# Retention output of three heads turned by VectorE in SBUF, its hi and lo parts made two halves later

## Chip, cores, metric

One core of a Trainium2 chip runs the whole block in one launch. The metric is the device time of an execution in microseconds. Engines: TensorE (PE), VectorE (DVE), ScalarE (ACT), GpSimd (POOL) and SyncE (SP, which issues the loads).

## The reference

One layer on x of 256 tokens x 2048 features in float32:

```
x = x + 0.5 * swiglu(rms_norm(x, norm_ffn1_w), gate1, up1, down1)   # hidden width 5632
p = rms_norm(x, norm_mix_w) @ w_in                                  # 5376 columns
A = sliding-window attention with sinks, 16 heads of 64             # 1024 columns
ro = multiscale_retention(rq, rk, rv)                               # 4 heads of 256
ro = (ro - mean(ro)) * rsqrt(var(ro) + EPS) * ret_gn_w              # per head and token
R = silu(r_g) * ro                                                  # 1024 columns
x = x + concat(A, R) @ w_out
x = x + 0.5 * swiglu(rms_norm(x, norm_ffn2_w), gate2, up2, down2)
out = rms_norm(x, norm_final_w)
```

The change lies between the normalised R of a head and its product with w_out.

## The kernel before, in words

**Products in three passes.** Every large product runs in the type fp32r on split operands. ScalarE copies raw weights into w_hi (L692), VectorE makes w_lo = raw - w_hi (L918), and TensorE adds three products per tile: hi x hi, hi x lo, lo x hi (L376 to L378). The activations are split in the same way. The unit of work is a half: 256 rows of a weight by 512 columns, that is 2 row tiles x 2 token tiles x 3 = 12 products. `half(g, k, ...)` waits for lo_ready of its half, and its last product increments half_used.

**Order.** All engines follow a written-out order of halves. `position(g, k)` on ScalarE and VectorE splits the half that lies LEAD = 4 ahead: ScalarE waits until half k has been used, since the buffers w_hi and w_lo hold four halves; VectorE follows it. Each engine works its queue strictly in order, so whatever stands in front of a `position` delays that split. SP loads 1 MB (two halves) at a time into four raw slots, and waits for lo_ready of the halves that lay in the slot (L286).

**Output projection, halves q = 0 to 31** (L631 to L656 on TensorE, L849 to L883 on ScalarE, L1203 to L1245 on VectorE). Halves 0 to 15 multiply the attention half of w_out, four halves per 512 output columns, and the four retention heads are computed between them, head hd in halves 4 hd to 4 hd + 3. Halves 16 to 31 use the retention output. The steps of head hd:

- after half 4 hd + 2, TensorE: retention_scores (L599), into the PSUM bank B_UP; queries and keys of the heads 0 to 2 were turned earlier by VectorE, those of head 3 are turned by TensorE (retention_start, L570) behind half 12;
- q = 4 hd + 2, VectorE: scores times decay (L1222), into SBUF;
- after half 4 hd + 3, TensorE: retention_out (L609), waits for that product;
- q = 4 hd + 3, VectorE: add of the output columns into x (L1033), bn_stats (L1227), bn_aggr (L1230), then y_raw = (out - mean) * gate (L1237);
- GpSimd: variance + EPS to the power -1/2 (L1310, L1312);
- q = 4 hd + 4, ScalarE: y = y_raw * that factor, two activations of 128x256 into the buffer att (L875), behind the split and the Silu of the next head's gate (L867);
- after half 4 hd + 5, TensorE: retention_turn (L613), four transposes of 128x128 through the identity into B_UP (issued at L405, called at L617);
- q = 4 hd + 5, ahead of that position's split: ScalarE makes the hi part, xT_hi = turned * gn_w, two activations (L854), and VectorE the lo part, two instructions (L1208).

retention_scores of the next head waits for that lo part (L589), since it overwrites B_UP. y of the next head waits until the turn has read att (L873). At q = 12 VectorE also copies the turned keys of head 3 (L1218).

`turn_head` (L1113) and `turn_probs` (L1106) are VectorE turns of earlier stages: `dve.transpose` on 32 partitions turns blocks of 32x32 in one instruction, so 16 instructions make a full turn of 128 partitions. kT_all holds the keys of the attention heads, 1024 elements per partition, and has no reader once the attention is done.

Of the kernel before, what the change touches and what calls it, by code (L numbers as in the profile page):

```python
# [20 lines left out]
P = 128  # L21
D = 2048
SEQ = 256
# [14 lines left out]
RH = 4  # L38
# [17 lines left out]
FFN1, MIX, FFN2, FINAL = range(4)  # L56
PAIRS = KT // 2
HEAD_TURN = {5: (0, 3), 12: (3, 7), 13: (7, 11), 14: (11, 14), 15: (14, 16)}
LATE = 2
SQ = 32  # L60
TURNED = 8
# [21 lines left out]
ACT = mybir.ActivationFunctionType  # L83
# [6 lines left out]
def build(nc, x_d, xT_d, g1, u1, d1, w_in, sinks_d, gn_d, w_out, g2, u2, d2, fw_d, ident_d, cos_d, sin_d,  # L90
          decay_d, out_d):
    ffn_w = [(g1, u1, d1), (g2, u2, d2)]
    with ExitStack() as ctx:
# [3 lines left out]
        def sem(name):  # L97
            return ctx.enter_context(nc.semaphore(name))
# [4 lines left out]
        gn_w = sb("gn_w", [P, 8])  # L103
# [23 lines left out]
        xT_hi = sb("xT_hi", [P, KT, SEQ], F32R)  # L127
        xT_lo = sb("xT_lo", [P, KT, SEQ], F32R)
# [17 lines left out]
        kT_all = sb("kT_all", [P, KV, T, 2, P])  # L146
        v_all = sb("v_all", [P, KV, T, 2, HD])
        kT = sb("kT", [P, T, 2, P])
        v = sb("v", [P, T, 2, HD])
# [14 lines left out]
        scores = probsT[:, 0, 0:3 * P]  # L164
        y_raw = probsT[:, 1, :].rearrange("p (t c) -> p t c", t=T)
        y = att

        head = proj[:].rearrange("p t c -> p (t c)")
        norms_raw = head[:, 0:3 * KT]
# [3 lines left out]
        ps = ctx.enter_context(nc.psum_tensor("ps", [P, 8, W], F32))  # L173
        B_GATE, B_UP, B_DOWN = 0, 2, 4
# [69 lines left out]
        y_raw_ready = sem("y_raw_ready")  # L244
        y_ready = sem("y_ready")
        y_turned = sem("y_turned")
        retT_hi_ready = sem("retT_hi_ready")
        retT_lo_ready = sem("retT_lo_ready")
        last_done = sem("last_done")
# [117 lines left out]
        def _(pe):  # L367
# [213 lines left out]
            def retention_scores(hd):  # L581

                if hd < RH - 1:
                    pe.wait_ge(head_turned, hd + 1)
                else:
                    pe.wait_ge(rqT_ready, 1)
                    pe.wait_ge(rkT_ready, 1)
                if hd:
                    pe.wait_ge(retT_lo_ready, hd)  # L589
                for m in range(T):  # L590
                    out = ps[:, B_UP, 2 * P * m:2 * P * m + SEQ - m * P].rearrange("p (t c) -> p t c", c=P)
                    for dt in range(2):
                        if hd < RH - 1:
                            keys = turned_head(hd)[:, m, RD + dt * P:RD + (dt + 1) * P]
                            queries = turned_head(hd)[:, m:T, dt * P:(dt + 1) * P]
                        else:
                            keys = rkT[:, dt, m * P:(m + 1) * P]
                            queries = rqT[:, dt, m * P:SEQ].rearrange("p (t c) -> p t c", c=P)
                        mm = pe.matmul(out, keys, queries, start=dt == 0, stop=dt == 1)  # L599
                mm.then_inc(scores_done, 1)  # L600
# [12 lines left out]
            def retention_turn(hd):  # L613
                pe.wait_ge(y_ready, hd + 1)
                for k2 in range(2):
                    for t in range(T):
                        mm = turn(B_UP, k2 * SEQ + t * P, y[:, t, k2 * P:(k2 + 1) * P])  # L617
                mm.then_inc(y_turned, 1)
# [12 lines left out]
            for q in range(32):  # L631
                n, k = q // 4 % ND, q % 4
                if q < 16:
                    if n == 0:
                        pe.wait_ge(attT_lo_ready, 1 + k + 1)
                    if n >= 2 and k == 0:
                        pe.wait_ge(x_added, X_OUT + n - 1)
                    half(G_OUT, q, attT_hi, attT_lo, 2 * k, B_DOWN + 2 * (n % 2), k == 0, k == 3)
                else:
                    if n == 0:  # L640
                        pe.wait_ge(retT_lo_ready, k + 1)
                    if k == 0:
                        pe.wait_ge(x_added, X_OUT + 4 + n - 1)
                    half(G_OUT, q, xT_hi, xT_lo, 8 + 2 * k, B_DOWN + 2 * (n % 2), k == 0, k == 3)
                if q < 16:
                    if k == 0 and n == RH - 1:
                        retention_start(n)
                    if k == 2:
                        retention_scores(n)
                    if k == 3:  # L650
                        retention_out(n)
                if q % 4 == 1 and 5 <= q <= 17:
                    retention_turn(q // 4 - 1)
                if q == 26:
                    for p in (2, 3):
                        turn_x(FFN2, p)  # L656
# [4 lines left out]
        def _(act):  # L661
# [185 lines left out]
                position(G_OUT - 1, k, W_LAST if k < 8 - LEAD else W)  # L847
            proj_out(NI - 1, B_GATE, W_LAST)
            for q in range(32):  # L849
                if q % 4 == 1 and 5 <= q <= 17:  # L850
                    hd = q // 4 - 1
                    act.wait_ge(y_turned, hd + 1)
                    for k2 in range(2):
                        a = act.activation(xT_hi[:, 8 + 2 * hd + k2, :], ps[:, B_UP, k2 * SEQ:(k2 + 1) * SEQ],  # L854
                                           ACT.Copy, scale=gn_w[:, 2 * hd + k2:2 * hd + k2 + 1])
                    a.then_inc(retT_hi_ready, 1)
                position(G_OUT, q)
                if q % 4 == 0 and q < 16:
                    hd = q // 4
                    if hd == RH - 1:  # L860
                        act.wait_ge(rqk_turned, 1)
                        act.activation(rqT.rearrange("p k s -> p (k s)"), ps[:, B_GATE, :],
                                       ACT.Copy).then_inc(rqT_ready, 1)
                    gate = proj[:, :, R_G + hd * RD:R_G + (hd + 1) * RD]
                    if hd == 0:
                        act.wait_ge(proj_ready, 2 + NI)
                    act.activation(gate, gate, ACT.Silu).then_inc(gate_ready, 1)  # L867
                if q % 4 == 0 and 4 <= q <= 16:
                    hd = q // 4 - 1
                    act.wait_ge(gn_ready, hd + 1)  # L870
                    act.wait_ge(y_raw_ready, T * (hd + 1))
                    if hd:
                        act.wait_ge(y_turned, hd)  # L873
                    for t in range(T):
                        a = act.activation(y[:, t, :], y_raw[:, t, :], ACT.Copy, scale=gn_rstd[:, hd, t:t + 1])  # L875
                    a.then_inc(y_ready, 1)
                if q == 22:
                    squares(FFN2, 0)
                if q in (27, 29):
                    for p in range(2):  # L880
                        xT(FFN2, q - 27 + p)
                if q == 26:
                    squares(FFN2, 1)  # L883
# [28 lines left out]
        def _(dve):  # L912
# [99 lines left out]
            def turn_first_x(p0, p1):  # L1012

                if p0 == 0:
                    dve.wait_ge(x_added, X_OUT + 4 + 1)
                    dve.wait_ge(rqT_ready, 1)
                    dve.wait_ge(rkT_ready, 1)
                for piece in range(p0, p1):
                    dst, src = piece // 4, piece % 4
                    out = ps[dst * SQ:(dst + 1) * SQ, 0:2, :].rearrange(  # L1020
                        "p b (j t c) -> p t (b j) c", j=2, t=T)[:, :, :, src * SQ:(src + 1) * SQ]
                    blocks = x[src * SQ:(src + 1) * SQ, :, 0:W].rearrange(
                        "p t (k c) -> p t k c", k=4)[:, :, :, dst * SQ:(dst + 1) * SQ]
                    m = dve.transpose(out, blocks)
                if p1 == 16:
                    m.then_inc(first_x_turned, 1)

            def add(g, k, n, scale):

# [96 lines left out]
            def in_pair(i, j=None):  # L1126
                for k in range(16):
# [47 lines left out]
                    if k == 11:  # L1175
                        m.then_inc(probsT_ready, 1)
                    if k in HEAD_TURN and j > 0:
                        turn_head(j - 1, *HEAD_TURN[k])
# [22 lines left out]
            for k in range(8):  # L1201
                position(G_OUT - 1, k, W_LAST if k < 8 - LEAD else W)
            for q in range(32):  # L1203
                if q % 4 == 1 and 5 <= q <= 17:
                    hd = q // 4 - 1
                    dve.wait_ge(retT_hi_ready, hd + 1)
                    for k2 in range(2):
                        a = dve.scalar_tensor_tensor(  # L1208
                            out=xT_lo[:, 8 + 2 * hd + k2, :], in0=ps[:, B_UP, k2 * SEQ:(k2 + 1) * SEQ],
                            scalar=gn_w[:, 2 * hd + k2:2 * hd + k2 + 1], in1=f32(xT_hi[:, 8 + 2 * hd + k2, :]),  # L1210
                            op0=ALU.mult, op1=ALU.subtract)
                    a.then_inc(retT_lo_ready, 1)
# [6 lines left out]
                if q % 4 == 2 and q < 16:  # L1219
                    hd = q // 4  # L1220
                    dve.wait_ge(scores_done, hd + 1)
                    dve.tensor_tensor(scores, ps[:, B_UP, 0:3 * P], decay[:, hd, :], ALU.mult).then_inc(scores_ready, 1)  # L1222
                if q % 4 == 3 and q < 16:
                    hd = q // 4
                    dve.wait_ge(ret_done, hd + 1)
# [175 lines left out]
```

## Time and profile before

| | |
|---|---|
| Median of 3 runs | 1801.34 us (1801.06 to 1801.75) |
| Profiled execution | 1801.74 us |
| its span in the profile | 1799.8 us |
| Granted TensorE clock, mean | 0.999 |
| TensorE products busy | 1790.2 us (99%) |
| TensorE weight loads busy | 1480.1 us (82%) |
| VectorE busy | 1247.9 us (69%) |
| ScalarE busy | 817.7 us (45%) |
| GpSimd busy | 61.0 us (3%) |
| HBM | 192 GB/s over the span |

In the profile PE are products, PEld TensorE's weight loads, which overlap the products. Busy times are sums over instructions; an instruction's record can overlap that of its successor, so steps are read from start to start. L12 is line 12 of the kernel.

### The profile page before, as it was taken

What the parts mean: (1) busy time and instruction counts of PE and PEld (TensorE: products, weight loads), DVE (VectorE), ACT (ScalarE), POOL (GpSimd) and SP (SyncE); (2) the same over time, 40 slices, a digit from 0 to 9 for tenths busy, and PEclk for the clock granted to TensorE, in tenths of its full rate; (3) what the DMA queues carried; (4) which work ended last, traced back from release to release, by engine and by line L of the source; (5) the groups of instructions that cost most, each with busy time, mean ns of one, the idle gap of its engine ahead of it and who ended that gap; (6) DMA issues with size and microseconds to landing.
All of it is one profiled execution on the core that took longest, in us unless ns stands there. A gap on an engine that the chain in (4) does not pass through costs nothing.

```text
span 1799.8 us, 22433 instructions
## 1 busy us (share of the span) xinstructions
PE 1790.2 (99%) x8132; PEld 1480.1 (82%) x8132; DVE 1247.9 (69%) x1559; ACT 817.7 (45%) x983; POOL 61.0 (3%) x60
## 2 busy tenths in 40 slices
PE   9999999999999999999999999999999999999998
PEld 7888888888888888888888888888888888888886
DVE  6676676676676678667888675676676667667668
ACT  6434444443444444555555445443443443444444
POOL 0000000000000000002222000000000000000000
PEclk9999999999999999999999999999999999999999
DMA  9655565565556555555546456556556555655652
GB/s 380 206 187 190 198 194 187 192 200 191 188 195 199 187 188 200 172 188 173 177 163 210 141 187 210 187 192 199 192 187 197 197 188 188 200 195 186 191 201 98
DMA packets 175583, 346.56 MB, mean 193 GB/s; under 512 B 5952, under 2 KB 8640, under 8 KB 175424
## 3 DMA queue, kind: packets, MB, share of 16 engines
q1 hardware_dynamic: 174976, 345.35, 58.0%
q10 hardware_dynamic: 576, 0.81, 0.1%
q8 instruction: 18, 0.29, 0.1%
q14 instruction: 13, 0.11, 0.0%
HBM read 344.04 MB, written 2.10 MB: 192 GB/s over the span
## 4 chain that ended last, share of the span: by engine, by line
PE 98%; DMA 0%; ACT 0%; issue 0%; DVE 0%; SPq 0%; POOLq 0%; POOL 0%; DVEq 0%; ACTq 0%
PE ps L376 32%; PE ps L378 32%; PE ps L377 32%; PE ps L405 1%; DMA raw<-in_g 0%; PE ps L609 0%; PE ps L599 0%; PE ps L514 0%; PE ps L527 0%; ACT w_hi L669 0%; PE ps L482 0%; PE ps L481 0%; PE ps L480 0%; SPq L332 0%; ACT xT_hi L676 0%
## 5 line engine op out<-in xcount | busy, mean ns | idle before, releaser
L918 DVE TENSOR_TENSOR w_lo<-raw,w_hi 128x1024 fp32r<-128x1024 f32 x644 | 798.5, 1242 | 511.9 <-ACT w_hi L692 510.1
L692 ACT ACTIVATE w_hi<-raw 128x1024 fp32r<-128x1024 f32 x644 | 681.1, 1058 | 948.1 <-PE ps L378 941.1
L376 PE MATMUL ps<-w_hi,xT_hi 128*128 128x512 f32 (+1 forms) x1808 | 703.4, 389 | 0.2 <-DVE xT_lo L951 0.2
L377 PE MATMUL ps<-w_lo,xT_hi 128*128 128x512 f32 (+1 forms) x1808 | 700.9, 388 | 0.0
L378 PE MATMUL ps<-w_hi,xT_lo 128*128 128x512 f32 (+1 forms) x1808 | 700.9, 388 | 0.0
L376 PEld LDWEIGHTS ps<-w_hi,xT_hi 128*128 128x128 f32 x1808 | 339.6, 188 | 70.6 <-DVE xT_lo L951 0.9
L378 PEld LDWEIGHTS ps<-w_hi,xT_lo 128*128 128x128 f32 x1808 | 339.7, 188 | 69.6
L377 PEld LDWEIGHTS ps<-w_lo,xT_hi 128*128 128x128 f32 x1808 | 339.7, 188 | 68.6
L378 PE MATMUL ps<-w_hi,hT_lo 128*128 128x512 f32 x640 | 249.2, 389 | 0.0
L376 PE MATMUL ps<-w_hi,hT_hi 128*128 128x512 f32 x640 | 249.2, 389 | 0.0
L377 PE MATMUL ps<-w_lo,hT_hi 128*128 128x512 f32 x640 | 249.2, 389 | 0.0
L981 DVE STREAM_TRANSPOSE ps<-h 32x256 f32<-32x256 f32 x352 | 160.5, 456 | 7.8
L378 PEld LDWEIGHTS ps<-w_hi,hT_lo 128*128 128x128 f32 x640 | 120.2, 188 | 24.9
L376 PEld LDWEIGHTS ps<-w_hi,hT_hi 128*128 128x128 f32 x640 | 120.2, 188 | 24.9
L377 PEld LDWEIGHTS ps<-w_lo,hT_hi 128*128 128x128 f32 x640 | 120.2, 188 | 24.9
L1033 DVE SCALAR_TENSOR_TENSOR x<-ps,x 128x512 f32<-128x512 f32 x188 | 120.4, 682 | 0.1
L1268 POOL TENSOR_TENSOR rstd<-ms_eps,minus_half 128x2 f32<-128x2 f32 (+1 forms) x5 | 3.2, 640 | 1498.4 <-DVE ms_eps L961 1498.4
L376 PE MATMUL ps<-w_hi,attT_hi 128*128 128x512 f32 x112 | 45.3, 404 | 0.0
L378 PE MATMUL ps<-w_hi,attT_lo 128*128 128x512 f32 x112 | 43.8, 391 | 0.0
L377 PE MATMUL ps<-w_lo,attT_hi 128*128 128x512 f32 x112 | 43.7, 390 | 0.0
L971 DVE SCALAR_TENSOR_TENSOR h<-ps,rstd,sg 128x512 f32<-128x512 f32 x44 | 30.9, 743 | 0.0
L1109 DVE STREAM_TRANSPOSE probsT<-probs 32x256 f32<-32x256 f32 x64 | 27.9, 436 | 1.1
(116 smaller groups left out, 531.6 us busy)
## 6 DMA issues: line engine op xcount, KB each, us to landing
raw<-in_u SPq DMA_DIRECT2D x88, 1024.0 KB, 5.1
raw<-in_d SPq DMA_DIRECT2D x88, 1024.0 KB, 4.9
raw<-in_g SPq DMA_DIRECT2D x85, 1024.0 KB, 5.1
raw<-in_w_in SPq DMA_DIRECT2D x40, 1024.0 KB, 4.9
raw<-in_w_out SPq DMA_DIRECT2D x16, 1024.0 KB, 5.0
raw<-in_g SPq DMA_DIRECT2D x4, 512.0 KB, 8.1
x<-in_x SPq DMA_DIRECT2D x4, 512.0 KB, 12.9
raw<-in_w_in SPq DMA_DIRECT2D x4, 512.0 KB, 3.6
```

The lines of the kernel that those rows point to most:

```text
L376: pe.matmul(out, xh, wh, start=first and j == 0, stop=False)
L377: pe.matmul(out, xh, wl, start=False, stop=False)
L378: mm = pe.matmul(out, xl, wh, start=False, stop=last and j == 1)
L405: return pe.transpose(ps[0:src.shape[1], bank, col:col + P], src, ident[:])
L692: act.activation(w_hi[:, k % LEAD, :, 0:width], words[:, :, 0:width], ACT.Copy).then_inc(hi_ready, 1)
L918: dve.tensor_tensor(w_lo[:, k % LEAD, :, 0:width], words[:, :, 0:width], f32(w_hi[:, k % LEAD, :, 0:width]), ALU.subtract).then_inc(lo_rea ...
L971: dve.scalar_tensor_tensor(out=h[:, t, :], in0=ps[:, B_UP + t, :], scalar=rstd[:, (FFN1, FFN2)[f], t:t + 1], in1=sg[:, t, :], op0=ALU.mult ...
L981: return dve.transpose(out, blocks)
L1033: a = dve.scalar_tensor_tensor(out=xb, in0=ps[:, B_DOWN + 2 * (n % 2) + t, :], scalar=scale, in1=xb, op0=ALU.mult, op1=ALU.add)
L1109: m = dve.transpose(probsT_of[d * SQ:(d + 1) * SQ, :, c * SQ:(c + 1) * SQ], probs_of[c * SQ:(c + 1) * SQ, :, d * SQ:(d + 1) * SQ])
L1268: pool.tensor_tensor(rstd[:, norm, t0:t1], ms_eps[:, norm, t0:t1], minus_half[:, t0:t1], ALU.pow).then_inc(rstd_ready, 1)
```

## The change

For the heads 0 to 2 TensorE turns nothing. VectorE turns y with 16 instructions into the first 512 elements of kT_all (yT): six at the end of its work of q = 4 hd + 4, six at q = 4 hd + 5, four at q = 4 hd + 6 (there behind the decay product). ScalarE and VectorE make the hi and lo parts from yT at q = 7, 11 and 15, ahead of those positions' splits, in place of q = 5, 9 and 13. Head 3 stays as it was: TensorE turns it behind half 17. The wait of retention_scores on the lo part goes. y of a head waits until VectorE has turned the head before.

```diff
+TURN_Y = {0: (0, 6), 1: (6, 12), 2: (12, 16)}
...
+        yT = kT_all[:].rearrange("p g t v c -> p (g t v c)")[:, 0:2 * SEQ].rearrange("p (k s) -> p k s", k=2)
...
-                if hd:
-                    pe.wait_ge(retT_lo_ready, hd)
...
-                if q % 4 == 1 and 5 <= q <= 17:
-                    retention_turn(q // 4 - 1)
+                if q == 4 * RH + 1:
+                    retention_turn(RH - 1)
...
             for q in range(32):
-                if q % 4 == 1 and 5 <= q <= 17:
+                if q in (7, 11, 15, 17):
                     hd = q // 4 - 1
-                    act.wait_ge(y_turned, hd + 1)
+                    if hd < RH - 1:
+                        act.wait_ge(yT_ready, hd + 1)
+                    else:
+                        act.wait_ge(y_turned, 1)
                     for k2 in range(2):
-                        a = act.activation(xT_hi[:, 8 + 2 * hd + k2, :], ps[:, B_UP, k2 * SEQ:(k2 + 1) * SEQ],
-                                           ACT.Copy, scale=gn_w[:, 2 * hd + k2:2 * hd + k2 + 1])
+                        turned = yT[:, k2, :] if hd < RH - 1 else ps[:, B_UP, k2 * SEQ:(k2 + 1) * SEQ]
+                        a = act.activation(xT_hi[:, 8 + 2 * hd + k2, :], turned, ACT.Copy, scale=gn_w[:, 2 * hd + k2:2 * hd + k2 + 1])
...
                     if hd:
-                        act.wait_ge(y_turned, hd)
+                        act.wait_ge(yT_ready, hd)
...
+            def turn_y(hd, p0, p1):
+
+                if p0 == 0:
+                    dve.wait_ge(y_ready, hd + 1)
+                for piece in range(p0, p1):
+                    dst, src = piece // 4, piece % 4
+                    out = yT.rearrange("p k (t c) -> p t k c", c=P)
+                    blocks = y[:].rearrange("p t (k c) -> p t k c", c=P)
+                    m = dve.transpose(out[dst * SQ:(dst + 1) * SQ, :, :, src * SQ:(src + 1) * SQ],
+                                      blocks[src * SQ:(src + 1) * SQ, :, :, dst * SQ:(dst + 1) * SQ])
+                if p1 == 16:
+                    m.then_inc(yT_ready, 1)
...
-                if q % 4 == 1 and 5 <= q <= 17:
+                if q in (7, 11, 15, 17):
                     hd = q // 4 - 1
                     dve.wait_ge(retT_hi_ready, hd + 1)
                     for k2 in range(2):
                         a = dve.scalar_tensor_tensor(
-                            out=xT_lo[:, 8 + 2 * hd + k2, :], in0=ps[:, B_UP, k2 * SEQ:(k2 + 1) * SEQ],
+                            out=xT_lo[:, 8 + 2 * hd + k2, :],
+                            in0=yT[:, k2, :] if hd < RH - 1 else ps[:, B_UP, k2 * SEQ:(k2 + 1) * SEQ],
...
+                if q < 16 and q >= 4 and q % 4 in TURN_Y:
+                    turn_y(q // 4 - 1, *TURN_Y[q % 4])
```

## Rows read from the trace of the kernel before

**Rows 1.** The page: shares of the chain that ended last, by engine

```profile
PE 98%; DMA 0%; ACT 0%; issue 0%; DVE 0%; SPq 0%; POOLq 0%; POOL 0%; DVEq 0%; ACTq 0%
```

**Rows 2.** What TensorE waited for: in total, times, longest us

```profile
PE ps L376 <- DVE xT_lo L951: 0.2, 1, 0.2
```

**Rows 3.** One round: length, busy of PE, PEld, DVE, ACT, POOL, granted clock, DMA

```profile
990.00:1004.00 14.00, 14.00 (x67) 11.67 (x66) 9.11 (x15) 6.25 (x10) 0.93 (x2) 1.00 0.45 150
```

**Rows 4.** Timeline of TensorE: start us, length us, engine, line, operands, count

```profile
996.60 1.46 PE L609 MATMUL ps<-proj,probsT 128*128 128x256 f32 x6
997.70 0.58 PE L376 MATMUL ps<-w_hi,attT_hi 128*128 128x512 f32 x1
...
1003.36 0.60 PE L405 MATMUL ps<-ident,att 128*128 128x128 f32 x4
1003.71 0.48 PE L376 MATMUL ps<-w_hi,attT_hi 128*128 128x512 f32 x1
1004.03 0.40 PE L377 MATMUL ps<-w_lo,attT_hi 128*128 128x512 f32 x1
1004.26 0.39 PE L378 MATMUL ps<-w_hi,attT_lo 128*128 128x512 f32 x1
...
1010.62 1.46 PE L609 MATMUL ps<-proj,probsT 128*128 128x256 f32 x6
...
1025.57 1.46 PE L609 MATMUL ps<-proj,probsT 128*128 128x256 f32 x6
...
1032.33 0.60 PE L405 MATMUL ps<-ident,att 128*128 128x128 f32 x4
```

**Rows 5.** VectorE's turns: group (count, busy, mean ns), then timeline around one four

```profile
L1109 DVE STREAM_TRANSPOSE probsT<-probs 32x256 f32<-32x256 f32 x64 | 27.9, 436 | 1.1
...
940.79 1.23 DVE L918 TENSOR_TENSOR w_lo<-raw,w_hi 128x1024 fp32r<-128x1024 f32 x1
942.05 1.78 DVE L1109 STREAM_TRANSPOSE probsT<-probs 32x256 f32<-32x256 f32 x4
943.85 1.23 DVE L918 TENSOR_TENSOR w_lo<-raw,w_hi 128x1024 fp32r<-128x1024 f32 x1
```

**Rows 6.** VectorE copies of two widths: group, busy us, mean ns

```profile
L1141 DVE COPY kT_all<-ps 64x256 f32<-64x256 f32 x2 | 0.8, 406 | 0.0
...
L1142 DVE COPY kT_all<-ps 64x128 f32<-64x128 f32 x2 | 0.5, 272 | 0.0
```

**Rows 7.** Timeline of VectorE in the output projection

```profile
997.88 1.23 DVE L918 TENSOR_TENSOR w_lo<-raw,w_hi 128x1024 fp32r<-128x1024 f32 x1 [2.38 <-ACT w_hi L692]
999.02 1.28 DVE L1033 SCALAR_TENSOR_TENSOR x<-ps,x 128x512 f32<-128x512 f32 x2
1000.22 0.75 DVE L1227 BATCH_NORM_STATS2 stats<-ps 128x6 f32<-128x256 f32 x2
...
1001.29 0.88 DVE L1237 SCALAR_TENSOR_TENSOR probsT<-ps,mv,proj 128x256 f32<-128x256 f32 x2
1002.09 1.22 DVE L918 TENSOR_TENSOR w_lo<-raw,w_hi 128x1024 fp32r<-128x1024 f32 x1
...
1029.20 0.75 DVE L1227 BATCH_NORM_STATS2 stats<-ps 128x6 f32<-128x256 f32 x2
```

**Rows 8.** Timeline of ScalarE in the output projection

```profile
988.27 0.89 ACT L875 ACTIVATE att<-probsT,gn_rstd 128x256 f32<-128x256 f32 x2
...
1003.99 0.84 ACT L854 ACTIVATE xT_hi<-ps,gn_w 128x256 fp32r<-128x256 f32 x2 [0.76 <-PE ps L405]
1004.72 1.06 ACT L692 ACTIVATE w_hi<-raw 128x1024 fp32r<-128x1024 f32 x1
...
1031.30 0.91 ACT L875 ACTIVATE att<-probsT,gn_rstd 128x256 f32<-128x256 f32 x2 [0.43 <-POOL gn_rstd L1312]
```

**Rows 9.** Timeline of VectorE, then TensorE, at head 0's product

```profile
981.84 0.55 DVE L1222 TENSOR_TENSOR probsT<-ps,decay 128x384 f32<-128x384 f32 x1
...
983.65 0.58 PE L376 MATMUL ps<-w_hi,attT_hi 128*128 128x512 f32 x1
```

More of the change, by code:

```diff
@@ L246, in build @@
         y_turned = sem("y_turned")
+        yT_ready = sem("yT_ready")
         retT_hi_ready = sem("retT_hi_ready")
```

## The prediction, made before the changed kernel was built

> **What bounds the kernel now.** I began with the page: the chain that ended last is 98% TensorE [rows 1]. The list of what TensorE waited for is next: behind a wait at the start it has nothing over 0.2 us in the whole span [rows 2]. So every instruction taken off TensorE should pay in full, and every wait put on it should cost in full. The timelines of the output projection (961 to 1040 us) say what is there. TensorE is busy for all of the 14.0 us of one head's round [rows 3], and the four turns of one head stand between two halves of twelve products [rows 4]. VectorE is busy for 9.1 us of them; the rest it waits for ScalarE's splits, which wait for TensorE. Two hand-overs run the other way. TensorE's retention_out cannot start before VectorE's decay product (L1222), and TensorE's turn of the last head (L617) cannot start before the chain bn_stats, y_raw, GpSimd's power, ScalarE's y (L875).
>
> **Removed: twelve TensorE turns.** The turns begin at 1003.36 and the next half at 1003.71, 0.35 us later. That half's first step is 0.32 us (1003.71 to 1004.03) where products of the timeline otherwise follow each other in 0.23 [rows 4]. So a head's turns cost 0.35 + 0.09, rounded up to 0.45 us. Three heads: 1.35 us off. That is all the change can give. The removed wait on retT_lo_ready gives nothing: TensorE's list has no wait for xT_lo of L1208.
>
> **Added: 48 VectorE turns of 32x128.** The trace has none of this shape. Its SBUF-to-SBUF turns are 32x256, 436 ns each [rows 5]. A copy of 256 elements takes 406 ns and one of 128 takes 272 [rows 6], so half the elements save 134 ns and leave the fixed part: 436 - 134 = 302 ns. Turns in a row do not overlap: four of them begin 1.80 us before the next split (942.05 to 943.85; other fours 1.78 to 1.80), 0.448 us each, 12 ns over their duration. So 0.302 + 0.012 = 0.315 us per turn (rounded up), 5.04 us per head, 1.89 for six and 1.26 for four. The bounds are half of the 448 ns, 0.224, and the whole, 0.448. I take 0.315, since the copies of the same two widths show how a VectorE instruction shrinks. The split in front of a turn also costs 1.26 us to the turn's start, where it costs 1.14 to other work [rows 5, 7].
>
> The rule that speaks against this price is the Trainium skill's table in VectorE: DVE Perf Modes, section "The TRN2 errata — SBUF-src ops pay a fixed extra latency per instruction": 58 cycles plus one per element at 0.96 GHz, an estimate of 194 ns for 128 elements. By the same table our turn of 256 would take 327 ns, and the row says 436, so the trace disagrees, and I keep the row.
>
> **Moved: the parts hi and lo.** ScalarE and VectorE now make them at q = 7, 11, 15, behind yT_ready, ahead of their splits of halves 11, 15, 19. ScalarE waits there with the weight split queued behind it; VectorE then waits for ScalarE. From the last turn, hi takes 0.03 + 0.90 us (two activations from SBUF as L875's pair), and the next w_lo starts 0.95 us after xT_lo: ScalarE's w_hi begins 0.79 after hi's start (0.90 less the overlap of 0.11 between 1003.99 + 0.84 and 1004.72), takes 1.06, and hands over in 0.03, which is 1.88, or 0.95 behind 0.93 [rows 8]. The source in SBUF or PSUM makes no difference for VectorE that these rows show. The change moves no DMA issue. SP's loads wait on lo_ready; those splits come some 2 to 3 us later, but lo of half 11 is then ready near 1000.2 us, before TensorE needs it (half 11 began after 1006.5). That covers both.
>
> **The schedule, in steps between starts.** VectorE's first turn of head 0 starts when y is there: 988.27 + 0.89 + 0.03 = 989.19 [rows 8]. Then 1.89, split 9 with 1.26, 1.89, split 10 with 1.14: the decay product of head 1 starts at 995.37. TensorE can go on 0.55 + 0.16 after such a start (981.84 + 0.55 = 982.39 against 983.65 less the unheld step of 1.10, 996.60 to 997.70 [rows 4, 9]), at 996.08. Without its turns it is there at 996.60 - 0.45 = 996.15. The slack of head 1 is used up to nothing.
>
> From this decay to the next VectorE now does: decay 0.58, four turns 1.26, wait for hi 0.93, xT_lo 0.95, split 1.14, two adds 1.20, bn_stats and bn_aggr 1.07, y_raw 0.80 and split 1.14 (y arrives 1031.30 + 0.91 + 0.03 - 1029.20 = 3.04 us after bn_stats, 0.03 after that split), six turns 1.89, split 1.26, six turns 1.89, split 1.14 [rows 5, 7, 8]. That is 15.28 us. TensorE's round is 1010.62 - 996.60 - 0.45 = 13.57 us. **VectorE becomes the bound of these rounds.**
> - Head 2: decay at 995.37 + 15.28 = 1010.65, product at 1011.36; TensorE is there at 996.15 + 13.57 = 1009.72. Stall 1.64.
> - Head 3: one more copy, L1218, 0.70 (an estimate: the copy of 256 elements takes 0.41 us and one of 128 takes 0.27, so 512 take some 0.68 [rows 6]): decay at 1026.63, product at 1027.34; TensorE (1025.57 - 1010.62 - 0.45 = 14.50 later) at 1025.86. Stall 1.48.
> - Turn of head 3: bn_stats comes 0.58 + 1.26 + 0.93 + 0.95 + 1.14 + 1.20 = 6.06 after that decay, at 1032.69, and the turn 3.13 after bn_stats (1032.33 - 1029.20 [rows 4, 7]): 1035.82. TensorE is there 6.76 after the product (1032.33 - 1025.57), at 1034.10. Stall 1.72.
>
> Stalls 4.84, saved 1.35: **+3.5 us**. In the schedule the turn moves from 1032.33 to 1035.82. Behind it VectorE has idle time again, and nothing is carried on. The profiled execution took 1801.74 us (span 1799.8), 0.40 above the median of the runs; so 1805.2 for a profile and 1804.8 for the median. A measurement can tell this kernel from no change at about 0.2%, 3.6 us, so the forecast lies just inside. Each 0.01 us on a turn moves the sum by 0.48.
>
> **The rivals.**
> - *The turns are short, and the change is faster.* At 0.224 us a turn (the lower bound) VectorE's round is 13.8, and decays keep up; only the last turn waits, 0.7, net -0.7: 1800.7. For it: other VectorE instructions start 0.09 before their predecessor ends (split 1.23 us long, adds 1.14 later [rows 7]). Against it: the turns of the trace do not overlap [rows 5]. It decides below 0.242 us, where stalls and saving balance. By the Trainium skill's errata table, with 0.194 + 0.012, it would be -1.3. The Trainium skill also has a rule on overlap, VectorE: DVE Perf Modes, section "Two Vector instructions with no wait between them": an instruction whose start quadrant differs from its predecessor's is held until that has finished. By that rule all 48 are held but the first of a head; the trace agrees with 1.26 against 1.14 us.
> - *A turn costs as one of 256*, 0.448 us, if a strided turn has a fixed price: the round grows by 2.1 us, stalls reach head 1 too, +9.9: 1811.2. The copies speak against it [rows 6].
> - *A wait that I do not see takes more*: TensorE restarting after a real stall. No stall of TensorE over 0.2 us is in the trace behind the start [rows 2]. Should each of three restarts cost a further 0.3 to 1 us (a pair of products to four of them), the sum is +4.4 to +6.5: 1805.7 to 1807.8.
> - *Nothing binds*: all of VectorE's added work falls into its idle time, -1.35: 1800.0. 9.1 + 5.0 us already fill 14.1 of a round that would have to shrink to 13.6 [rows 3], before any hand-over. It is the end of the first rival and shares its chance.
>
> **How the numbers follow.** My case, turns of 0.28 to 0.35 us with three stalls, has 0.78 and its own range +1.8 to +5.2 (1803.1 to 1806.5); 0.36 of that lies above 3.6 us and 0.42 below. The faster rivals have 0.12; they cannot reach 0.2%, since 1.35 us are all there is, and they count as within. The dear turn has 0.05, the dear restarts 0.05, both slower. Slower 0.46, within 0.53, faster 0.01. The range goes down to 1802.0 (a turn of 0.254, a slice of the first rival) and up to 1807.2 (a turn of 0.35 and some dear restarts); left out are the bulk of the faster rivals and the dear turn, under 2 in 10.
>
> **What would show it.** In the changed profile: 48 turns of 32x128 at about 302 ns; TensorE idle before L609 (released by the decay product) about 1.6 and 1.5 us in heads 2 and 3, hardly at all in head 1; TensorE idle before its only turns of att, about 1.7 us, released by L875's y; ScalarE waiting 4 to 6 us for the turned output at q = 7, 11, 15; ScalarE no longer waiting for TensorE's turns but once. It is wrong if L609 shows no idle time, if the turns take 0.22 or 0.45 us, or if TensorE waits for w_lo.

## The result, and the profile after

| | before | changed |
|---|---|---|
| Median | 1801.07 us (18 runs, 1800.79 to 1802.45) | 1804.60 us (18 runs, 1804.26 to 1805.03) |
| Ratio, 95% interval | | 1.0018 (1.0012 to 1.0025) |
| Span of the profiled execution | 1799.8 us | 1803.0 us |
| Granted TensorE clock, mean | 0.999 | 0.999 |

The changed kernel is 3.5 us slower; 3.5 was forecast. The whole interval of the ratio lies above 1, so the slowdown is measured. The ratio itself lies inside the 0.2% that the prediction called no change, and its interval reaches past that on the slow side only.

The page of the changed kernel first: the busy times, and the shares of the chain that ended last, by engine and by line.

```profile
PE 1789.1 (99%) x8120; PEld 1477.5 (82%) x8120; DVE 1262.1 (70%) x1607; ACT 818.1 (45%) x983; POOL 61.0 (3%) x60
...
PE 96%; DVE 2%; ACT 1%; issue 0%; DMA 0%; SPq 0%; POOL 0%; POOLq 0%; DVEq 0%; ACTq 0%
PE ps L379 31%; PE ps L381 31%; PE ps L380 31%; DVE w_lo L922 1%; DVE kT_all L1040 1%; PE ps L408 0%; DMA raw<-in_g 0%; ACT w_hi L693 0%; PE ps L517 0%; PE ps L530 0%; DVE x L1050 0%; ACT w_hi L670 0%; DVE stats L1247 0%; PE ps L485 0%; ACT att L879 0%
```

TensorE has 12 instructions and about 1 us less to do, and its share of the chain falls from 98% [rows 1] to 96%: VectorE with 2% and ScalarE with 1% are now on it, with the lines of the splits (L922), the new turns (L1040) and y (L879). Next, what TensorE waited for in the whole span (total, times, longest, us).

```profile
PE ps L610 <- DVE probsT L1240: 2.6, 2, 1.5
PE ps L408 <- ACT att L879: 1.6, 1, 1.6
PE ps L624 <- DVE junk L1203: 1.4, 1, 1.4
```

L624 is the wait at the start that was there before. The others are new: two stalls before retention_out (L610), released by the decay product, and one before the turn of head 3 (L408), released by y. Where [rows 2] had nothing over 0.2 us behind the start, here stand 4.2. The timeline of TensorE has each in place; in brackets is the idle time before a row.

```profile
995.82 1.46 PE L610 MATMUL ps<-proj,probsT 128*128 128x256 f32 x6
996.93 0.58 PE L379 MATMUL ps<-w_hi,attT_hi 128*128 128x512 f32 x1
...
1005.30 1.47 PE L600 MATMUL ps<-proj 128*128 128x256 f32 x8
...
1009.15 0.39 PE L381 MATMUL ps<-w_hi,attT_lo 128*128 128x512 f32 x1
1011.06 1.56 PE L610 MATMUL ps<-proj,probsT 128*128 128x256 f32 x6 [1.51 <-DVE probsT L1240]
1012.27 0.58 PE L379 MATMUL ps<-w_hi,attT_hi 128*128 128x512 f32 x1
...
1021.57 1.47 PE L600 MATMUL ps<-probs 128*128 128x256 f32 x8
...
1026.94 1.56 PE L610 MATMUL ps<-proj,probsT 128*128 128x256 f32 x6 [1.12 <-DVE probsT L1240]
1028.15 0.58 PE L379 MATMUL ps<-w_hi,xT_hi 128*128 128x512 f32 x1
...
1035.51 0.66 PE L408 MATMUL ps<-ident,att 128*128 128x128 f32 x4 [1.55 <-ACT att L879]
1035.92 0.48 PE L379 MATMUL ps<-w_hi,xT_hi 128*128 128x512 f32 x1
```

These rows answer to [rows 4]. Head 1's product is not held: half 8 follows it by 1.11 us as before. From the scores to the product, an unheld round takes 4.08 us (1006.54 to 1010.62 in the kernel before; 1005.30 + 4.08 = 1009.38 here), but half 12 begins at 1012.27, which less the unheld 1.10 is 1011.17: a stall of 1.79 us. In the same way head 3's is 1027.05 for 1025.65, 1.40 us, and its turn 1035.57 (1035.92 less 0.35) for 1027.05 + 6.76 = 1033.81, 1.76 us. The sum is 4.95 us. It is more than the 4.2 of the list, because the list counts idle time only from the end of the last record, and an instruction that is not held starts before that end.

The timeline of VectorE, from the decay product of head 1 to that of head 2, and the copy in front of head 2's turns:

```profile
995.09 0.55 DVE L1240 TENSOR_TENSOR probsT<-ps,decay 128x384 f32<-128x384 f32 x1
995.67 1.26 DVE L1040 STREAM_TRANSPOSE kT_all<-att 32x128 f32<-32x128 f32 x4
997.91 0.88 DVE L1225 SCALAR_TENSOR_TENSOR xT_lo<-kT_all,gn_w,xT_hi 128x256 fp32r<-128x256 f32 x2 [0.98 <-ACT xT_hi L859]
998.86 1.23 DVE L922 TENSOR_TENSOR w_lo<-raw,w_hi 128x1024 fp32r<-128x1024 f32 x1
1000.00 1.28 DVE L1050 SCALAR_TENSOR_TENSOR x<-ps,x 128x512 f32<-128x512 f32 x2
1001.20 0.75 DVE L1247 BATCH_NORM_STATS2 stats<-ps 128x6 f32<-128x256 f32 x2
...
1003.07 1.22 DVE L922 TENSOR_TENSOR w_lo<-raw,w_hi 128x1024 fp32r<-128x1024 f32 x1
1004.26 1.87 DVE L1040 STREAM_TRANSPOSE kT_all<-att 32x128 f32<-32x128 f32 x6
1006.15 1.23 DVE L922 TENSOR_TENSOR w_lo<-raw,w_hi 128x1024 fp32r<-128x1024 f32 x1
1007.40 1.89 DVE L1040 STREAM_TRANSPOSE kT_all<-att 32x128 f32<-32x128 f32 x6
1009.31 1.23 DVE L922 TENSOR_TENSOR w_lo<-raw,w_hi 128x1024 fp32r<-128x1024 f32 x1
1010.45 0.55 DVE L1240 TENSOR_TENSOR probsT<-ps,decay 128x384 f32<-128x384 f32 x1
...
1019.55 0.69 DVE L1236 COPY probs<-ps 128x512 f32<-128x512 f32 x1
1020.15 1.86 DVE L1040 STREAM_TRANSPOSE kT_all<-att 32x128 f32<-32x128 f32 x6
```

This is [rows 7] with the new work in it. From decay to decay are 15.36 us (995.09 to 1010.45), and 15.89 to the next (1026.34), where TensorE would need 13.6 and 14.5. Only one gap is left in the round, the 0.98 us before xT_lo at 997.91, in which VectorE waits for ScalarE's hi part. The group of the new turns, and the busy times by engine of three stretches of 14 us (as [rows 3]):

```profile
L1040 DVE STREAM_TRANSPOSE kT_all<-att 32x128 f32<-32x128 f32 x48 | 14.5, 303 | 0.8
```

```profile
990.00:1004.00 14.00, 14.00 (x66) 11.65 (x65) 12.62 (x28) 5.46 (x9) 0.94 (x2) 1.00 0.39 136
1004.00:1018.00 14.00, 12.48 (x62) 10.22 (x61) 12.59 (x30) 6.16 (x9) 0.30 (x2) 1.00 0.35 118
1018.00:1032.00 14.00, 12.88 (x60) 10.49 (x59) 12.69 (x28) 5.51 (x8) 0.62 (x1) 1.00 0.33 122
```

A turn takes 303 ns. VectorE is busy for 12.6 us of 14 in every stretch, and TensorE, which had 14.0, for 12.5 and 12.9 in the second and third.

### The profile page after: what moved, and what is told of

It reads as the page before. It is cut to its first block, busy times and chain, and to the rows that moved or that the text cites. A ratio compares the mean times of both kernels' runs of the same rounds, so it can differ in the third digit from the quotient of the medians.

```text
span 1803.0 us, 22455 instructions
## 1 busy us (share of the span) xinstructions
PE 1789.1 (99%) x8120; PEld 1477.5 (82%) x8120; DVE 1262.1 (70%) x1607; ACT 818.1 (45%) x983; POOL 61.0 (3%) x60
## 4 chain that ended last, share of the span: by engine, by line
PE 96%; DVE 2%; ACT 1%; issue 0%; DMA 0%; SPq 0%; POOL 0%; POOLq 0%; DVEq 0%; ACTq 0%
PE ps L379 31%; PE ps L381 31%; PE ps L380 31%; DVE w_lo L922 1%; DVE kT_all L1040 1%; PE ps L408 0%; DMA raw<-in_g 0%; ACT w_hi L693 0%; PE ps L517 0%; PE ps L530 0%; DVE x L1050 0%; ACT w_hi L670 0%; DVE stats L1247 0%; PE ps L485 0%; ACT att L879 0%
## 5 line engine op out<-in xcount | busy, mean ns | idle before, releaser
L922 DVE TENSOR_TENSOR w_lo<-raw,w_hi 128x1024 fp32r<-128x1024 f32 x644 | 798.2, 1241 | 502.6 <-ACT w_hi L693 500.6
## 6 DMA issues: line engine op xcount, KB each, us to landing
x<-in_x SPq DMA_DIRECT2D x4, 512.0 KB, 12.9
```

The lines of the kernel that those rows point to most:

```text
L922: dve.tensor_tensor(w_lo[:, k % LEAD, :, 0:width], words[:, :, 0:width], f32(w_hi[:, k % LEAD, :, 0:width]), ALU.subtract).then_inc(lo_rea ...
```

## The experiments

Ten kernels, with 11 runs each, stand against 21 or 33 runs of the kernel before on the same chip. The effects are at most 1.6 us, near the spread of the runs (1800.8 to 1802.5 us for the kernel before), and the interval of each ratio reaches some 0.0009 to either side: by the medians alone none of the ten is told apart from no change. So a second measure stands beside the median, and the readings below rest on it and on the rows: a stretch inside the profile, from the first product of half 4 (983.65 us in the kernel before) to TensorE's first turn of x for the next norm (1057.31), 73.66 us. All that the change touches lies in it. In the changed kernel it is 983.34 to 1060.51, 77.17 us: +3.51. It comes from one profile of each kernel. The control e8 shows 0.01 us by it, and the two measures differ by up to 0.4 us.

| Kernel | median, us | before, same chip | difference | stretch, us | against before | forecast of theory A |
|---|---|---|---|---|---|---|
| e1, one head | 1802.25 | 1801.21 | +1.04 | 982.73 to 1057.65 | +1.26 | +1.2 to +1.3 |
| e2, half of the turns | 1799.64 | 1801.21 | -1.57 | 982.97 to 1055.35 | -1.28 | -1.1 |
| e3, one turn per head | 1799.65 | 1801.21 | -1.56 | 983.04 to 1055.26 | -1.44 | -1.35 |
| e4, parts behind | 1800.59 | 1801.21 | -0.62 | 984.10 to 1057.40 | -0.36 | -0.1 |
| e5, stats first | 1802.67 | 1801.49 | +1.18 | 983.12 to 1058.33 | +1.55 | +1.6 |
| e6, reordered | 1800.36 | 1801.49 | -1.13 | 982.87 to 1055.46 | -1.07 | -0.9 |
| e7, two heads | 1800.22 | 1801.49 | -1.27 | 984.05 to 1056.75 | -0.96 | -0.9 |
| e8, before with stats first | 1801.74 | 1801.49 | +0.25 | 983.90 to 1057.57 | +0.01 | 0 |
| e9, lo part sooner | 1799.59 | 1801.13 | -1.54 | 982.92 to 1055.13 | -1.45 | -1.4 |
| e10, turns added | 1801.89 | 1801.13 | +0.76 | 983.06 to 1057.50 | +0.78 | +0.9 |

Theory A is the prediction's: what VectorE does in program order comes too late for two hand-overs to TensorE. The rivals are named with the runs.

### e1: one head

```diff
-                if q == 4 * RH + 1:
-                    retention_turn(RH - 1)
+                if q % 4 == 1 and 4 * BY_DVE + 5 <= q <= 17:     # BY_DVE = 1
+                    retention_turn(q // 4 - 1)
...
-                if q in (7, 11, 15, 17):
+                if q in PART_Q:              # PART_Q = (7, 9, 13, 17)
...
-                if q < 16 and q >= 4 and q % 4 in TURN_Y:
+                if 4 <= q < 4 * BY_DVE + 4 and q % 4 in TURN_Y:
```

> Only head 0 is turned by VectorE; heads 1 to 3 by TensorE as before. Theory A (VectorE's own work in program order is late): head 0's turns push bn_stats of head 1 back by 1.2 us (1001.43 for 1000.22), y of head 1 has no slack before TensorE's turn, so TensorE idles some 1.7 us there and nowhere else: +1.2 to +1.3 us against the kernel before, in spite of 0.45 saved. Rival B (the cost needs VectorE overfilled for three rounds; one head's 5 us vanish in its idle time): -0.45 us, no idle time on TensorE.

The only new stall of TensorE, from its timeline:

```profile
1003.63 0.66 PE L410 MATMUL ps<-ident,att 128*128 128x128 f32 x4 [1.51 <-ACT att L885]
```

It stands before the turn of head 1, released by y, as theory A has it; rival B falls. One head's 5 us of VectorE work would fit in the idle time of its round, yet the run is slower by 1.3 us with 0.45 saved: what counts is where the work stands in VectorE's queue, ahead of a chain without slack. One head's turns and its moved parts stand there together in this run; e3, e4 and e10 take them apart.

### e2 and e3: fewer turns, all else the same

```diff
                 for piece in range(p0, p1):
+                    if piece % 2 != 1:          # e3: piece % 16 != 15
+                        continue
```

> Of each head's 16 VectorE turns only the 8 odd ones are issued (half of the turned output is left stale); waits, moved parts and the rest as in the changed kernel. Theory A: VectorE's round falls to 12.8 us, no decay product is late, the last turn waits 0.1 to 0.3 us: -1.1 us against the kernel before. Rival C (the moved parts and their waits on ScalarE and VectorE cost, whatever the turns take): still +1.5 us or more.

> Of each head's 16 VectorE turns only the last is issued (the rest of the turned output is left stale). Theory A: no stall anywhere on TensorE, the whole saving of the twelve TensorE turns is seen: -1.35 us against the kernel before. If the twelve turns were worth more or less than 0.45 us per head, this run shows it. Rival C: still slower than before.

Both land on theory A. Neither profile has a wait of TensorE's products before retention_out in its list; in e2 the last turn comes 0.18 us late, as forecast. e3 shows the whole worth of the twelve TensorE turns: 1.44 us, 0.48 per head. That the parts moved and the waits were added costs nothing that shows by itself, so rival C falls. With half of the turns 1.28 of the 1.44 us are already there.

### e4: the parts behind the splits

```diff
-        yT = kT_all[:].rearrange("p g t v c -> p (g t v c)")[:, 0:2 * SEQ].rearrange("p (k s) -> p k s", k=2)
+        yT_of = [kT_all[:].rearrange("p g t v c -> p (g t v c)")[:, b * 2 * SEQ:(b + 1) * 2 * SEQ].rearrange("p (k s) -> p k s", k=2) for b in range(2)]    # head hd: yT_of[hd % 2]
...
# VectorE, turn_y
                 if p0 == 0:
                     dve.wait_ge(y_ready, hd + 1)
+                    if hd > 1:
+                        dve.wait_ge(retT_lo_ready, hd - 1)
...
# ScalarE and VectorE, q = 7, 11, 15
-                (hi or lo part)
-                position(G_OUT, q)
+                position(G_OUT, q)
+                ... adds, bn_stats, bn_aggr, y_raw (VectorE)
+                (hi or lo part)
```

The lines in brackets stand for blocks of code that are moved as they are.

> All 48 turns; the hi part stands behind ScalarE's split of that position and the lo part at the end of VectorE's work of q = 7, 11, 15, with two yT buffers in turn. Theory A: VectorE no longer waits 0.95 us per head for hi with splits, adds and bn_stats behind it; bn_stats comes 1.9 us earlier per head; stalls before the products fall to 0.8 and 0.4 us, the one before the last turn goes: -0.1 us against the kernel before, 3.6 below the changed kernel. Rival D (the turns' 15 us on VectorE alone make the cost, wherever the parts stand): +3.5 us as the changed kernel.

VectorE's timeline, decay of head 1 to decay of head 2:

```profile
995.84 0.55 DVE L1252 TENSOR_TENSOR probsT<-ps,decay 128x384 f32<-128x384 f32 x1
996.42 1.26 DVE L1052 STREAM_TRANSPOSE kT_all<-att 32x128 f32<-32x128 f32 x4
997.85 1.23 DVE L932 TENSOR_TENSOR w_lo<-raw,w_hi 128x1024 fp32r<-128x1024 f32 x1 [0.17 <-ACT w_hi L693]
999.00 1.28 DVE L1062 SCALAR_TENSOR_TENSOR x<-ps,x 128x512 f32<-128x512 f32 x2
1000.19 0.75 DVE L1259 BATCH_NORM_STATS2 stats<-ps 128x6 f32<-128x256 f32 x2
...
1002.06 0.87 DVE L1277 SCALAR_TENSOR_TENSOR xT_lo<-kT_all,gn_w,xT_hi 128x256 fp32r<-128x256 f32 x2
...
1010.16 0.55 DVE L1252 TENSOR_TENSOR probsT<-ps,decay 128x384 f32<-128x384 f32 x1
```

The turns follow the decay as in the changed kernel, but the split begins at once after them (997.85), bn_stats comes 4.35 us after the decay product (995.84 to 1000.19) in place of 6.11, and the gap before the lo part is gone. The round is 14.32 us in place of 15.36. With the 48 turns still there the kernel is 3.9 us faster than the changed one by the stretch, and at least as fast as the one before. Rival D, that the turns' time makes the whole cost wherever it stands, falls. A part of it stays: read as in the changed kernel, the products of heads 2 and 3 are still 0.73 and 0.29 us late (forecast 0.8 and 0.4) and the last turn 0.02, 1.04 us in all, since 14.32 is still more than TensorE's 13.6.

### e10: the turns without the move

```diff
 # the kernel before, VectorE, q = 4 to 14
+                if q < 16 and q >= 4 and q % 4 in TURN_Y:
+                    turn_y(q // 4 - 1, *TURN_Y[q % 4])
 # ScalarE, before y of a head
                     if hd:
                         act.wait_ge(y_turned, hd)
+                        act.wait_ge(yT_ready, hd)
```

> The kernel before, with the 48 VectorE turns added at the changed kernel's places, their result read by nobody; TensorE's turns and the parts stay where they were. Theory A: decay products of heads 1 to 3 are each late by 0.2 to 0.35 us, bn_stats and y are in time: +0.9 us against the kernel before; the other 4 us of the changed kernel's stalls then belong to the moved parts, whose wait for hi stands in front of split, adds and bn_stats. Rival D (the turns' time alone makes the stalls): about +4.8 us, the changed kernel's +3.5 and the saving it no longer has.

What held TensorE's weight loads before retention_out (in the changed kernel 3.8 us in 3):

```profile
PEld ps L612 <- DVE probsT L1239: 1.5, 4, 0.4
```

So each half of the change is nearly harmless without the other: 48 turns alone cost 0.8 us (e10), the moved parts nearly alone (e3, with one turn per head) nothing that shows, and both in the changed kernel's order give 4.95 us of stalls. In e10 VectorE's hand-overs are each 0.2 to 0.3 us late. But e10 also keeps TensorE's turns, and with them an unheld round of 14.0 us in place of 13.6, which gives VectorE 0.45 us more per head; it makes the turns look cheaper than they are beside the short round. The fairer split is by e4, where that round is short: with the parts behind the splits the turns make 1.04 us of stalls, and with the parts in front 3.9 more. In the changed kernel the hi part cannot begin before the last turn, VectorE stands in front of its split, adds and bn_stats until ScalarE has made it, and the delay is carried into the next head's turns.

### e5, e6, e7, e9: other orders of the same work, and e8 as their control

e5 and e8 move one block on VectorE; e6 has that, e4's parts, and TURN_Y below; e7 has TURN_Y below, two heads, their parts at q = 8 and 12 ahead of the splits, and the two yT buffers; e9 is e6 with the lo part one place sooner.

```diff
 # e5, e8 (on the kernel before), e6, e9: VectorE, q = 3, 7, 11, 15
+                bn_stats, bn_aggr, y_raw
                 position(G_OUT, q)
                 add(G_OUT, q, q // 4 % ND, 1.0)
-                bn_stats, bn_aggr, y_raw
 # e6, e9
-TURN_Y = {0: (0, 6), 1: (6, 12), 2: (12, 16)}
+TURN_Y = {0: (0, 8), 2: (8, 16)}
 # e7
+TURN_Y = {0: (0, 4), 1: (4, 8), 2: (8, 16)}
 # e9, against e6
                 bn_stats, bn_aggr, y_raw
+                (lo part)
                 position(G_OUT, q)
                 add(G_OUT, q, q // 4 % ND, 1.0)
-                (lo part)
```

> The changed kernel with bn_stats, bn_aggr and y_raw ahead of the split and the adds in VectorE's work of q = 3, 7, 11, 15. Theory A: y of head 3 is early, the stall before the last turn (1.7 us) goes; VectorE's round keeps its length, so the stalls before the products of heads 2 and 3 stay at about 1.6 and 1.4 us: +1.6 us against the kernel before. Rival E (the three stalls have one common cause and go together): near -1.35.

> Control: the kernel before with VectorE's bn_stats chain ahead of its split and adds. All theories: no change, within 0.2 us, since TensorE waits for nothing there; a gain would mean that e5 and e6 owe part of theirs to the reordering itself.

> All 48 turns, eight at q = 4 hd + 4 and eight behind the decay product of q = 4 hd + 6, none at 4 hd + 5; bn_stats chain ahead of split and adds; hi and lo behind the splits; two yT buffers. Theory A: decay products and y are in time, only half 18 may wait some tenths for the lo part of head 2: -0.9 us against the kernel before (1800.2), 4.4 below the changed kernel. Rival D (the VectorE time of the turns costs wherever it stands): slower than before.

> Heads 0 and 1 turned by VectorE, four turns at q = 4 hd + 4, four at 4 hd + 5, eight behind the decay product of 4 hd + 6; parts at q = 8 and 12; heads 2 and 3 by TensorE as before. Theory A: VectorE's slack covers all of it, no stall: -0.9 us, the saving of eight TensorE turns. Rival D: slower than before.

> e6 with the lo part of q = 7, 11, 15 between the bn_stats chain and VectorE's split, in place of behind the adds. Theory A: the lo part of head 2 comes 2.3 us sooner, half 18 no longer waits for it (0.36 us in e6's profile), nothing else gets late: the full saving of the twelve TensorE turns, as the run with one turn per head: -1.4 us in the output projection against the kernel before. Rival: ScalarE's hi is not there when VectorE asks for it, and split and adds behind it become late: no better than e6.

TensorE's waits in e5:

```profile
PE ps L610 <- DVE probsT L1258: 2.3, 2, 1.3
...
PE ps L379 <- DVE xT_lo L955: 0.3, 1, 0.3
```

The wait for y is gone and the two for the decay product stay: the stalls have two causes, the length of VectorE's round and the place of bn_stats in it, not one. The control e8 changes nothing (0.01 us in the stretch), so the place of bn_stats gains nothing by itself. What held TensorE's weight loads in e6:

```profile
PEld ps L379 <- DVE xT_lo L1277: 0.4, 1, 0.4
PEld ps L610 <- DVE probsT L1270: 0.3, 1, 0.3
```

The 0.4 us for xT_lo is the lo part of head 2 before half 18, as expected; e9 takes it away. Its stretches of 14 us:

```profile
990.00:1004.00 14.00, 14.00 (x66) 11.71 (x65) 13.44 (x31) 6.47 (x9) 0.93 (x2) 1.00 0.44 138
1004.00:1018.00 14.00, 14.00 (x70) 11.79 (x69) 13.64 (x30) 6.94 (x10) 0.93 (x2) 1.00 0.41 145
1018.00:1032.00 14.00, 14.00 (x68) 11.71 (x67) 13.60 (x32) 6.09 (x10) 0.93 (x2) 1.00 0.36 128
```

VectorE is busy for 13.4 to 13.6 us of 14 and TensorE for all 14.0. All 48 turns are hidden. That does not mean that VectorE's round is as short as TensorE's. The scores and the product of the heads 1 to 3, with the decay product between them:

```profile
991.29 1.47 PE L600 MATMUL ps<-proj 128*128 128x256 f32 x8
993.72 0.55 DVE L1280 TENSOR_TENSOR probsT<-ps,decay 128x384 f32<-128x384 f32 x1
...
1004.85 1.47 PE L600 MATMUL ps<-proj 128*128 128x256 f32 x8
1007.85 0.55 DVE L1280 TENSOR_TENSOR probsT<-ps,decay 128x384 f32<-128x384 f32 x1
...
1019.31 1.47 PE L600 MATMUL ps<-probs 128*128 128x256 f32 x8
1022.57 0.55 DVE L1280 TENSOR_TENSOR probsT<-ps,decay 128x384 f32<-128x384 f32 x1
```

From decay to decay VectorE takes 14.13 and then 14.72 us (with the copy) and shows no wait in them; TensorE's rounds are 13.56 and 14.46. The decay product starts 2.43, then 3.00, then 3.26 us behind the scores, and TensorE is held only beyond about 3.36 (the product comes 4.08 behind the scores, and in the changed kernel a held one began 0.72 after the decay product: 1011.17 less 1010.45). So VectorE falls behind in each round, and with three heads the lead of 0.93 us lasts to the end with 0.10 left. In the changed kernel the first of these distances was already 3.35 (995.09 less 991.74), with twelve turns of head 0 in front of the decay product in place of eight. By this reading a fourth head turned in the same way would hold TensorE; that is an estimate, and no run has one. The stretch is as short as e3's, which hardly turns anything; no more is to be had from these twelve TensorE turns. e9 beats the kernel before by 1.54 us in the median (ratio 0.9992, interval 0.9983 to 1.0001, which by itself does not exclude no change) and the changed kernel by 5.0 us in the stretch. e7 reaches two thirds of that with less reordering.

## Why the prediction was right

**The turns' price.** 302 ns forecast, 303 measured; 0.315 from start to start, as six turns take 1.87 to 1.89 us. It was the term on which all hung (0.48 us of the sum per 0.01 us). The errata table of the Trainium skill in VectorE: DVE Perf Modes, section "The TRN2 errata — SBUF-src ops pay a fixed extra latency per instruction", which would have made it 194 ns as an estimate, is off for this shape too (the section itself says, for another copy, that the table's row comes out too low), and the rival that it went with fell. The Trainium skill's rule in the same page's section "Two Vector instructions with no wait between them" agrees with the rows here: turns that change quadrant (a group of 32 partitions) do not overlap, 0.315 us from start to start for 0.303 of duration. For a turn that starts in the quadrant of its predecessor there is one case that does not wait for y: the copy of 0.69 us is followed by head 2's first turn after 0.60 us (1019.55 to 1020.15). I had put 0.70 there, though I had written that the first turn of a head is not held.

**The saving.** 0.45 us per head forecast, 0.48 by e3 and e9 (1.44 and 1.45 us for three). I counted the turns and the first slow step after them and left out that the rest of that half runs a little slower too: in the kernel before, half 10 goes from 1003.71 to the scores at 1006.54, 2.83 us, and half 9 takes 2.72.

**The stalls.** Forecast 1.64, 1.48 and 1.72 us, measured 1.79, 1.40 and 1.76. The first is larger by 0.15: the round was 0.08 longer than my sum, by steps of 0.01 to 0.05 (the lo part starts 2.24 after the start of the last four turns, forecast 2.19), and head 1 had less slack, 0.73 us from decay to product (995.09 to 995.82) where I had 0.78. The second is smaller by the copy. Head 1 had no stall, as forecast. Sum 4.95 against 4.84, less 1.44 against 1.35: 3.51 against 3.49. Each of the two terms was 0.1 too small, and they cancel: that each came within 0.1 is the mechanism's merit, the agreement to 0.02 is luck.

**What hides the rest.** ScalarE waited 3.97, 5.77 and 5.38 us at q = 7, 11 and 15 (forecast 4 to 6), and its weight split stood behind:

```profile
1012.33 0.91 ACT L859 ACTIVATE xT_hi<-kT_all,gn_w 128x256 fp32r<-128x256 f32 x2 [5.77 <-DVE kT_all L1040]
1013.14 1.04 ACT L693 ACTIVATE w_hi<-raw 128x1024 fp32r<-128x1024 f32 x1
```

No wait of TensorE for w_lo came of it. The lo part of half 11's weights was there at 1000.09 (998.86 + 1.23), half 11 began at 1006.52. No restart cost more than I had counted: the half behind head 3's held turn comes 0.41 us after it, where 0.35 is usual, 0.06 us.

**What the prediction did not say.** It gave the round as one sum and did not ask which entry could be moved. Putting the parts behind the splits (e4) brings bn_stats 1.76 us nearer to the decay product and shortens the round by 1.04 us (15.36 to 14.32): these microseconds were an effect of order, not of work. My rival "nothing binds" was argued down with 9.1 + 5.0 = 14.1 us of busy time against a round of 13.6. Its figure was right: VectorE's round in e9 is 14.13 us against 13.56. The conclusion was too strong: e9 does bind nothing with the same work. A round that is longer by 0.57 us does not stop TensorE at once, it eats the lead that VectorE has at the first head, and there are only three heads. What I had left out was to compare the excess, round by round, with that lead, and to see that the order of the turns sets it.

## What to carry to other kernels

When work moves from the bounding engine to one with idle time, compare not its busy share but its round with the bounding engine's, step by step from start to start, and look at what stands behind the new instructions in its queue: a hand-over without slack pays for all of it. A round that is too long costs nothing as long as the lead lasts, so count the rounds too. A wait for another engine belongs behind the work that others wait for, not in front of it. Where a sum comes out against a change, its entries tell which order would turn it.

## What was not expected

VectorE, with no wait from decay to decay and rounds longer than TensorE's (14.13 us against 13.56 in e9), held up nobody: the lead at the first head paid for three rounds. And the two halves of a change, with 0.8 and 0 us of cost by themselves, made 4.95 us of stalls together.
